# Forgetting attention inside a long kernel: paired score products, outputs in four banks, one table load at the stage's end

**Profile.** How to read it: one execution, slowest core, us unless ns; L and a number is a source line. 1 busy time by engine, 2 the same in 40 slices (tenths; PEclk the granted TensorE clock), 3 DMA queues, 4 the chain that set the end, 5 groups by cost and what they waited for, 6 DMA issues and landing times.

```text
span 1596.0 us, 29271 instructions
## 1 busy us (share of the span) xinstructions
PE 1543.1 (97%) x11720; PEld 1419.5 (89%) x11720; DVE 790.1 (50%) x1053; ACT 766.6 (48%) x1054; POOL 515.2 (32%) x201
## 2 busy tenths in 40 slices
PE   7999999999999999999989999999999999999997
PEld 7999988887999998999976899999999987899996
DVE  4444446467544444434555544345443488754343
ACT  5444364335534453443565544436444478454433
POOL 2443400000444345344342243443434300043442
PEclk9999999999999999999999999999999999999999
DMA  6555431134545535544532355444554452245442
GB/s 254 200 190 197 171 119 68 55 108 158 192 169 192 196 120 198 195 178 178 201 115 74 124 198 192 181 179 163 196 197 183 172 198 93 91 174 197 175 180 92
DMA packets 48086, 259.93 MB, mean 163 GB/s; under 512 B 5376, under 2 KB 5632, under 8 KB 27296
## 3 DMA queue, kind: packets, MB, share of 16 engines
q1 hardware_dynamic: 47664, 258.68, 44.0%
q10 hardware_dynamic: 288, 0.34, 0.1%
q0 software_dynamic: 80, 0.14, 0.0%
HBM read 258.08 MB, written 1.05 MB: 162 GB/s over the span
## 4 chain that ended last, share of the span: by engine, by line
PE 89%; ACT 4%; DVE 4%; issue 1%; DMA 1%; POOL 1%; SPq 0%; DVEq 0%; POOLq 0%; ACTq 0%
PE banks L367 81%; PE banks L1257 1%; ACT gu_hi L338 1%; DVE gu_lo L347 1%; DMA raw_gu<-units_gu 1%; DVE x L474 1%; PE banks L1264 1%; ACT arena L402 1%; PE banks L2048 1%; PE banks L2643 0%; ACT h_hi L385 0%; PE banks L1234 0%; PE banks L2047 0%; DVE arena L2371 0%; ACT arena L2253 0%
## 5 line engine op out<-in xcount | busy, mean ns | idle before, releaser
L360 POOL TENSOR_TENSOR dn_lo<-raw_dn,dn_hi 128x1024 fp32r<-128x1024 f32 x138 | 479.9, 3477 | 905.9 <-ACT dn_hi L343 887.3
L367 PE MATMUL banks<-h_hi,gu_hi 128*128 128x256 f32 x2256 | 644.2, 286 | 11.3 <-DVE h_lo L418 6.7
L367 PE MATMUL banks<-h_hi,gu_lo 128*128 128x256 f32 x2256 | 640.3, 284 | 0.0
L367 PE MATMUL banks<-h_lo,gu_hi 128*128 128x256 f32 x2256 | 640.3, 284 | 0.0
L347 DVE TENSOR_TENSOR gu_lo<-raw_gu,gu_hi 128x2048 fp32r<-128x2048 f32 x161 | 370.2, 2300 | 218.5 <-ACT gu_hi L338 218.3
L367 PEld LDWEIGHTS banks<-h_hi,gu_hi 128*128 128x128 f32 x2256 | 434.5, 193 | 18.5 <-issue 6.1
L367 PEld LDWEIGHTS banks<-h_lo,gu_hi 128*128 128x128 f32 x2256 | 434.5, 193 | 6.1 <-issue 1.4
L367 PEld LDWEIGHTS banks<-h_hi,gu_lo 128*128 128x128 f32 x2256 | 434.2, 192 | 0.0
L338 ACT CAST gu_hi<-raw_gu 128x2048 fp32r<-128x2048 f32 x161 | 306.3, 1903 | 40.1 <-DMA raw_gu<-units_gu 24.8
L482 ACT ACTIVATE silu<-silu 128x256 f32<-128x256 f32 x132 | 55.2, 418 | 520.0 <-DVE silu L490 519.9
L367 PE MATMUL banks<-dn_hi,act_hi 128*128 128x512 f32 x528 | 207.6, 393 | 3.4 <-POOL dn_lo L360 3.4
(11 more groups left out here) (336 smaller groups left out, 1324.3 us busy)
## 6 DMA issues: line engine op xcount, KB each, us to landing
raw_gu<-units_gu SPq DMA_DIRECT2D x161, 1024.0 KB, 5.8
raw_dn<-units_dn SPq DMA_DIRECT2D x162, 512.0 KB, 3.5
x<-x_in SPq DMA_DIRECT2D x2, 512.0 KB, 5.2
raw_gu<-units_gu SPq DMA_DIRECT2D x2, 512.0 KB, 7.5
out<-x SPq DMA_DIRECT2D x1, 1024.0 KB, 3.9
cst<-constants SPq DMA_DIRECT2D x1, 688.0 KB, 12.2
lora<-low_rank SPq DMA_DIRECT2D x1, 512.0 KB, 12.9
arena<-final_gain SPq DMA_DIRECT2D x1, 512.0 KB, 4.1
```

The lines of the kernel that those rows point to most:

```text
L360: nc.gpsimd.tensor_tensor(dn_lo[:, p, 0:n], raw_dn[:, p, 0:n], dn_hi[:, p, 0:n].bitcast(F32), ALU.subtract).then_inc(dn_lo_ready, 1)
L367: ins = nc.tensor.matmul(out, a, b, start=first and i == 0, stop=last and i == 2)
```

**Starting point.**

| | before |
|---|---|
| time, median of 3 (lowest to highest) | 1596.88 us (1595.38 to 1597.02) |
| the profiled execution | 1597.77 us, span 1596.0 us |
| TensorE matmul (PE) / weight load busy | 97% / 89% |
| VectorE / ScalarE / GpSimd busy | 50% / 48% / 32% |
| chain that ended last | PE 89%, ACT 4%, DVE 4%, issue 1%, DMA 1%, POOL 1% |
| granted TensorE clock, mean | 0.991 |

**Reference program.**

```python
def conv_module(a, g, conv_w, conv_b, ln_g, ln_b):
    u = a * jax.nn.sigmoid(g)
    u_pad = jnp.pad(u, ((0, 0), (CONV_WIDTH_2 - 1, 0), (0, 0)))
    y = lax.conv_general_dilated(
        u_pad, conv_w[:, None, :].astype(u.dtype), window_strides=(1,), padding="VALID",
        dimension_numbers=("NWC", "WIO", "NWC"), feature_group_count=D_CONV)
    y = y + conv_b.astype(y.dtype)
    y = layer_norm(y, ln_g, ln_b)
    return jax.nn.silu(y)

def forgetting_attention(q, k, v, f_logit):        # 8 heads of 64
    log_f = jax.nn.log_sigmoid(f_logit.astype(jnp.float32))
    cum = jnp.cumsum(log_f, axis=1).transpose(0, 2, 1)
    ...
        s = jnp.einsum("bqhd,bkhd->bhqk", qb, kb, preferred_element_type=jnp.float32) * scale
        s = s + cum[:, :, q0:q1, None] - cum[:, :, None, :q1]
        s = jnp.where(kpos[None, :] <= qpos[:, None], s, -jnp.inf)
        p = jax.nn.softmax(s, axis=-1)
        outs.append(jnp.einsum("bhqk,bkhd->bqhd", p.astype(vb.dtype), vb))
...
        y = jnp.concatenate([rms_norm(y_conv, out_norm_conv[l]),
                             rms_norm(y_attn, out_norm_attn[l])], axis=-1)
        x = x + y @ w_out[l]
        x = x + 0.5 * swiglu_ffn(rms_norm(x, ffn2_norm[l]), ffn2_w13[l], ffn2_w2[l])
```

**Patch.** It has three parts. The query-key products of two heads, which use the two halves of TensorE's rows, stand next to each other instead of head by head. The outputs of the four head pairs go to banks 6, 7, 4 and 5, each in its first half; the high and low parts are signalled for each block, and the squares come later, in one place, after the low parts. At the stage's end the table with logarithm and exponential is loaded once, the first weight unit of the next stage is rounded ahead of the wait for the last column sums, and the next stage then neither rounds that unit nor loads the table.

```diff
@@ ffn_all_act
-                for p in range(stages[s - 1] == "ffn", early):
+                for p in range(stages[s - 1] in ("ffn", "fox"), early):
                     hi_gu(act, b, p)
-                squares_act(act, s, 0)
+                squares_act(act, s, 0, loaded=stages[s - 1] == "fox")
@@ fox_act
             def outputs(g):
                 wait(act, FX, "pe", ("o", g))
                 for jj in range(2):
                     j = 2 * g + jj
-                    nc.scalar.activation(h_hi[:, 4 + j, :], banks[:, 6 + g, jj * T:(jj + 1) * T], ACT.Copy,
-                                         scale=pcol("out_attn", j))
-                done(nc.scalar.activation(sq_o[:, 2 * g:2 * g + 2, :].rearrange("p j t -> p (j t)"), banks[:, 6 + g, :],
-                                          ACT.Square), ("o", g))
+                    done(nc.scalar.activation(h_hi[:, 4 + j, :], banks[:, (6, 4)[g] + jj, 0:T], ACT.Copy,
+                                              scale=pcol("out_attn", j)), ("hi_attn", j))
...
             hi_dn(act, *unit(s, 8))
+            wait(act, FX, "dve", ("lo_attn", 3))
+            for g in range(2):
+                ins = nc.scalar.activation(sq_o[:, 2 * g:2 * g + 2, :], banks[:, (6, 4)[g]:(6, 4)[g] + 2, 0:T], ACT.Square)
+            done(ins, "sq_attn")
             hi_gu(act, *unit(s, 9))
...
             done(nc.scalar.activation(sq_z, z_ch, ACT.Square), "sq_conv")
+            nc.scalar.preload_act_table_set("natural_log_exp_and_others")
+            hi_gu(act, first_pair[s + 1], 0)
             wait(act, FX, "pe", "ss_conv")
             column_roots("conv", banks[:, 0, 0:2], FST["rs_conv"], 1.0 / RW)
@@ fox_dve
             def outputs(g):
-                wait(dve, FX, "act", ("o", g))
                 for jj in range(2):
                     j = 2 * g + jj
-                    ins = stt(out=h_lo[:, 4 + j, :], in0=banks[:, 6 + g, jj * T:(jj + 1) * T], scalar=pcol("out_attn", j),
-                              in1=h_hi[:, 4 + j, :].bitcast(F32), op0=ALU.mult, op1=ALU.subtract)
-                done(ins, ("lo_attn", g))
+                    wait(dve, FX, "act", ("hi_attn", j))
+                    done(stt(out=h_lo[:, 4 + j, :], in0=banks[:, (6, 4)[g] + jj, 0:T], scalar=pcol("out_attn", j),
+                             in1=h_hi[:, 4 + j, :].bitcast(F32), op0=ALU.mult, op1=ALU.subtract), ("lo_attn", j))
@@ fox_pe, scores
-                    for hh in (2 * i, 2 * i + 1):
+                    pair = (2 * i, 2 * i + 1)
+                    for hh in pair:
                         h = 4 * g + hh
-                        r, j = rows64(h % 2), h // 2
-                        bank = banks[:, hh, :]
-                        mm(bank[:, 0:3 * P], select_r[:, h:h + 1].to_broadcast([P, P]), c_rows[:, :],
+                        mm(banks[:, hh, 0:3 * P], select_r[:, h:h + 1].to_broadcast([P, P]), c_rows[:, :],
                            start=True, stop=False)
-                        mm(bank[:, 0:3 * P], fox_ident, fox_mask, start=False, stop=False)
-                        mm(bank[:, 0:P], q_ch[r, j, tokens(0)], k_ch[r, j, tokens(0)], start=False, stop=False)
-                        ins = mm(bank[:, P:3 * P], q_ch[r, j, tokens(1)], k_ch[r, j, :], start=False, stop=True)
+                        mm(banks[:, hh, 0:3 * P], fox_ident, fox_mask, start=False, stop=False)
+                    for q, keys, cols in ((0, slice(0, P), slice(0, P)), (1, slice(0, T), slice(P, 3 * P))):
+                        for hh in pair:
+                            r, j = rows64(hh % 2), 2 * g + i
+                            ins = mm(banks[:, hh, cols], q_ch[r, j, tokens(q)], k_ch[r, j, keys], start=False, stop=q == 1)
                     done(ins, ("scores", g, i))
@@ fox_pe, attend
-                        o = banks[rows64(h % 2), 6 + g, i * T:(i + 1) * T]
+                        o = banks[rows64(h % 2), (6, 4)[g] + i, 0:T]
@@ fox_pe, output projection
             out_row(0, 4, w, 0, True, False)
+            wait(pe, FX, "dve", ("lo_attn", 1))
             out_row(0, 5, w, D, False, False).then_inc(gu_used, 1)
             wait(pe, FX, "act", "diag")
+            wait(pe, FX, "act", "sq_attn")
+            wait(pe, FX, "dve", ("lo_attn", 3))
...
-            wait(pe, FX, "dve", ("lo_attn", 1))
             out_row(0, 6, dn(7), 0, False, False).then_inc(dn_used, 1)
```

More of the change, by code:

```diff
@@ L2157, in fox_names @@
             act += [("probsT", 0, 0)] + halves("probs", 1) + [("probsT", 0, 1), "v"] + halves("probsT", 1)
-            act += [("o", 0), ("o", 1), "ln_var", "rs_var", "ln_attn", "rs_attn", "silu"]
+            act += [("hi_attn", j) for j in range(4)] + ["sq_attn", "ln_var", "rs_var", "ln_attn", "rs_attn", "silu"]
             act += [("hi_conv", j) for j in range(4)] + ["sq_conv", "ln_conv", "rs_conv"]
@@ L2166, in fox_names @@
             dve += taps(1, 0, B[0]) + score(1, 0) + taps(1, B[0], B[1]) + score(1, 1) + halves("recip", 1)
-            dve += taps(1, B[1], B[2]) + [("lo_attn", 0)] + taps(1, B[2], B[3]) + [("lo_attn", 1)] + taps(1, B[3], B[4])
+            dve += taps(1, B[1], B[2]) + [("lo_attn", 0), ("lo_attn", 1)] + taps(1, B[2], B[3])
+            dve += [("lo_attn", 2), ("lo_attn", 3)] + taps(1, B[3], B[4])
             dve += [("bn", 0), ("bn", 1), ("mv", 0), ("mv", 1), ("yn", 0), ("yn", 1)]
```

**Predicted.** TensorE was taken to bound the kernel (97% busy). Scores 1.5, outputs 0.9 and stage end 2.1 summed to 4.5 us, cut to 4.2 in case row halves don't overlap, giving 1592.6 us, range 1590.0 to 1595.6.

**Effect.** The kernel needs nearly the same time, 0.23% less.

The changed kernel takes 1593.42 us (median of 20 runs) against 1596.58 us before (20 runs): a ratio of 0.9977, with a 95% interval from 0.9967 to 0.9986. That is faster by 0.23%, 3.7 us, between 2.2 and 5.3 us; the medians alone lie 3.2 us apart. The forecast was 1592.6 us, within 1590.0 to 1595.6.

A forecast was written before the change was run, and what follows sets the result against it.

The forecast's parts named there:

- a chance that products in the two row halves don't run at once: Score products: if the two row halves don't overlap, the saving is 3.0 us; for this chance 4.5 was cut to 4.2.
- The stage's end: End of stage: with the high part made before the last sum, TensorE's transposes of x start near 1393.6, 2.1 us sooner.
- The table loads: End of stage: the table loads leave the path too, but their gain lies inside the 2.1 us, adding nothing.
- Scores: Query-key products in two row halves run at once, saving 1.7 us per four heads; in the first group about 1.5 comes through.
- The second four heads: Second group's scores: the chain runs through VectorE's taps and maximum, then ScalarE, so the 1.7 us becomes a TensorE wait.
- Outputs: TensorE's 0.94 us idle for the outputs' low parts: moving squares and signalling low parts singly takes 0.9 us back.
- The feared slowdown: New wait near 2 us ahead of the outputs lowers TensorE's clock, losing some 7.5 us, 1600 us; slower by over 0.2%: 0.05.

**Why the prediction was right, and which step was off.**

The time fell by 0.23% (ratio 0.9977, interval 0.9967 to 0.9986), to 1593.42 us; 1592.6 us had been predicted, from a sum of 4.5 us cut to 4.2 for a chance that products in the two row halves don't run at once. The main cause, as the traces show it, is that three waits on the way through the stage got shorter. The largest, worth 2.16 us, lies at the stage's end, where VectorE could not add to x before it had made the low part of the next stage's weights, which waited on ScalarE for a table load and a rounding. The second, 1.55 us, is VectorE's wait for scores, and the third, 0.86 us, TensorE's wait for the low parts of the outputs.

- **The stage's end, predicted 2.1 us.** From the last projection product to the next stage's first product the changed kernel takes 2.98 us; with only this part put back it takes 5.14 us, and nothing else in the stage moves. The reasoning that the additions to x would then wait for the last projection products alone held: they start at 1389.79 us, released by such a product after 3.77 us of idling. That the size came out so near is in part luck. The prediction set the start of all 16 transposes of x against the start of the last 14 of them, and it let them start some 0.6 us behind the start of the last product; they now start 0.23 us behind it (1391.54 against 1391.31 us). The two slips go opposite ways.
- **The table loads, said to lie inside what the early rounding wins.** This step failed. With the early load kept and the rounding late the end takes 3.86 us, with the rounding early and no load by hand 3.91 us. So the rounding alone wins 1.23 us, not 2.1. The load on the path to the exponential, 1.28 us, delays the rounding; and the load of the next stage, also 1.28 us, which the prediction didn't follow, delays the squares and so the high parts of x. The 2.1 us came out only because the change removes both. The Trainium skill, "ScalarE: Activation LUTs", What ACT_TABLE_LOAD costs, puts a load at about 1283 ns and a drain of about 1380 ns beside it; here the load is 1.28 us, the function before it ends 0.02 us earlier, the next starts within 0.02 us of its end, and taking it out won 1.28 us, so in this place the measurement shows no such drain.
- **Scores, predicted 1.7 us saved on TensorE for four heads, by products that run at once, and 1.5 us coming through.** What came through is 1.55 us (31.75 to 30.20 us from the first score product to the first output product), the two waits of VectorE for scores, 0.75 and 0.78 us, that are gone. But TensorE saved 2.07 us (5.47 to 3.40 us for the first four heads), by two mechanisms where one was named. With both heads in one row half, and the order as changed, the four heads take 4.69 us: the order alone wins 0.78 us, and products in two halves at once 1.29 us, not 1.7. VectorE, still busy with the low part of a weight unit, takes back 0.5 us of the sum. The Trainium skill, "TensorEngine Tiling (Array Packing)", Key Properties, says that tiles work independently, and that a change of tiling mode drains the engine; the change has two such switches per pair of heads instead of four, and the trace agrees with both sentences: 0.86 us against 1.51 us for the same eight records, and 0.39 us per pair for the order, found at the records beside the switches.
- **The second four heads, predicted to win nothing, as the chain there runs over VectorE and ScalarE.** This held: TensorE's idle time between the first score product and the outputs grew from 0.5 us in one wait to 1.03, 0.55 and 1.47 us in three, each for VectorE or ScalarE.
- **Outputs, predicted 0.9 us.** The stretch from the outputs to the convolution's sums went from 9.50 to 8.46 us, and to 9.49 us with this part put back. Of these 1.03 us, 0.17 us went again in a wait for VectorE's taps of the convolution, so 0.86 us remain.
- **The feared slowdown, a clock fallen after the new wait.** It didn't come: the granted clock was 1.00 over the 1.47 us wait and over the output products after it. Its price, some 7.5 us for the outputs and two projection rows at half speed, was low: before the change they take 2.96 and 5.60 us at a clock of 1.00, so half speed would lose an estimated 8.6 us.

By the traces, scores (1.55), outputs (1.04), the taps and projection rows behind them (-0.19) and the end (2.16) sum to 4.56 us; this leaves out 0.22 us at the end that go with a clock that fell in the trace of before. The uncut sum of the prediction, 4.5 us, stands beside it, as the row halves did run at once. The measured 3.7 us has an interval from 2.2 to 5.3 us and agrees; whether it is more than 0.2%, to which the prediction gave a chance of 0.62, that interval, 0.14% to 0.33%, leaves open. What the times alone don't show is each part: with the row halves, the stage's end or the outputs put back, the ratios to the kernel before were 0.9972, 0.9978 and 0.9963, each with an interval of 0.002 to 0.003, and the kernel without the outputs' part came out no slower than the changed one. The parts are read from stretches of one trace each. In these traces nothing is spent again behind the stage, as from the first product of the next one to the end of the span all six kernels with the change take 197.2 us; that each part comes out in the median is inferred.

**What to carry to other kernels.**

Work on operands that are there early (rounding the next weights, loading the table that comes next) belongs ahead of a wait for something late, not behind it; where two such delays feed the same product by different paths, remove both, since each alone gave about 1.25 us here and both 2.16. Products of 64 rows in the two row halves ran at once here when they stood next to each other (eight records in 0.86 us instead of 1.51), and grouping them also saved switches between full and half rows; but count only what the engine that reads the scores can take up. Where a run's time spreads over several microseconds, check a saving of one in the trace between two fixed instructions.

**What the runs showed of the hardware that was not expected.**

- Two heads' 64-row products take 0.86 us in different row halves and 1.51 us in one; the order alone, with one switch from 128-row to 64-row products and back instead of two, was worth 0.39 us per pair.
- The granted clock differed between two traces with the same code and nearly the same idle times. In the kernel before it was 0.72 and then 0.50 in two successive stretches at the end of the stage, after idle times of 1.07 and 0.87 us; with the end of the stage put back in the changed kernel it was 1.00 after idle times of 1.07 and 0.88 us. The trace of before takes 0.22 us longer up to the next stage's first product and about 0.4 us longer behind it (197.6 against 197.2 us from there to the end of the span). Whether this belongs to the one execution or to the kernel isn't shown, and the sum of 4.56 us leaves it out.
- Seven profiled executions reached the first score product between 1319.03 and 1321.21 us, and a kernel's times spread over 6 to 10 us, so a part worth one microsecond can't be timed in a dozen runs.
